# Page places dealt anew, and another order of instructions in the merged stage of a two-layer hybrid decoder

**Trace summary.** How to read it: one execution, slowest core, us unless ns; L and a number is a source line. 1 busy time by engine, 2 the same in 40 slices (tenths; PEclk the granted TensorE clock), 3 DMA queues, 4 the chain that set the end, 5 groups by cost and what they waited for, 6 DMA issues and landing times.

```text
span 2019.8 us, 53406 instructions
## 1 busy us (share of the span) xinstructions
PE 1942.4 (96%) x22468; PEld 1805.6 (89%) x22468; DVE 1238.7 (61%) x2066; ACT 731.7 (36%) x1394; POOL 30.3 (2%) x143
## 2 busy tenths in 40 slices
PE   7999999998999999999999999999998999999997
PEld 7999888766799999999999988887677999999997
DVE  3475767778637666552255667687886386655423
ACT  3223434644534222232232234445535342222321
POOL 0000000000000000000000000000000000000000
PEclk9999899999999999999999998999998999999999
DMA  5225444143422332223332253432433223332332
GB/s 216 95 74 174 135 127 137 51 125 91 129 69 74 95 92 87 94 94 101 104 133 91 74 184 124 134 121 73 132 106 89 86 74 94 95 94 88 99 98 89
DMA packets 153010, 214.29 MB, mean 106 GB/s; under 512 B 18497, under 2 KB 118338, under 8 KB 151362
## 3 DMA queue, kind: packets, MB, share of 16 engines
q1 hardware_dynamic: 134050, 200.38, 31.6%
q10 hardware_dynamic: 18720, 10.49, 1.7%
HBM read 202.58 MB, written 16.59 MB: 109 GB/s over the span
## 4 chain that ended last, share of the span: by engine, by line
PE 74%; DVE 16%; ACT 4%; issue 2%; ACTq 1%; DMA 1%; DVEq 0%; SPq 0%
PE ps L893 18%; PE ps L895 18%; PE ps L894 18%; PE ps L1280 3%; DVE arena L2158 1%; DVE arena L2149 1%; DVE arena L2111 1%; PE ps L1251 1%; ACTq L762 1%; PE ps L914 1%; PE ps L1147 1%; PE ps L1244 1%; PE ps L1158 1%; PE ps L1265 1%; PE ps L915 1%
## 5 line engine op out<-in xcount | busy, mean ns | idle before, releaser
L895 PE MATMUL ps<-hm_hi,ring_lo 128*128 128x260 f32 x1568 | 445.3, 284 | 0.0
L1839 DVE TENSOR_TENSOR ring_lo<-ring,ring_hi 128x1024 fp32r<-128x1024 f32 x133 | 162.9, 1225 | 307.4 <-ACT ring_hi L1440 305.2
L893 PE MATMUL ps<-hm_hi,ring_hi 128*128 128x260 f32 x1040 | 297.0, 286 | 4.6 <-DVE hm_lo L1846 4.6
L895 PEld LDWEIGHTS ps<-hm_hi,ring_lo 128*128 128x128 f32 x1568 | 297.7, 190 | 0.0
L894 PE MATMUL ps<-hm_lo,ring_hi 128*128 128x260 f32 x1040 | 295.7, 284 | 0.0
L1440 ACT ACTIVATE ring_hi<-ring 128x1024 fp32r<-128x1024 f32 x133 | 140.9, 1060 | 326.1 <-DMA ring<-in_w 312.7
L893 PEld LDWEIGHTS ps<-hm_hi,ring_hi 128*128 128x128 f32 x1040 | 197.9, 190 | 7.1 <-issue 7.1
L895 PE MATMUL ps<-hf_hi,ring_lo 128*128 128x260 f32 x704 | 198.9, 283 | 0.0
L895 PE MATMUL ps<-in_hi,ring_lo 128*128 128x260 f32 x704 | 198.8, 282 | 0.0
L894 PEld LDWEIGHTS ps<-hm_lo,ring_hi 128*128 128x128 f32 x1040 | 198.0, 190 | 0.0
L1839 DVE TENSOR_TENSOR ring_lo<-ring,extra_hi 128x1024 fp32r<-128x1024 f32 x65 | 79.6, 1225 | 156.0 <-ACT extra_hi L1440 154.9
(11 more groups left out here) (442 smaller groups left out, 4501.9 us busy)
## 6 DMA issues: line engine op xcount, KB each, us to landing
ring<-in_w SPq DMA_DIRECT2D x202, 512.0 KB, 3.6
extra<-in_kv_cmp SPq DMA_DIRECT2D x96, 128.0 KB, 2.3
arena<-in_kv_cmp SPq DMA_DIRECT2D x80, 128.0 KB, 2.4
slot<-in_kv_cmp SPq DMA_DIRECT2D x80, 128.0 KB, 2.6
out_win_old<-in_win SPq DMA_DIRECT2D x16, 511.0 KB, 4.3
arena<-in_k_sel SPq DMA_DIRECT2D x72, 64.0 KB, 1.9
extra<-in_k_sel SPq DMA_DIRECT2D x72, 64.0 KB, 1.9
slot<-in_v_sel SPq DMA_DIRECT2D x72, 64.0 KB, 2.0
```

What stands on the lines that cost most here:

```text
L893: mmul(out, wh, hi[:, k, cols], start=(k == 0), stop=False)
L895: last = mmul(out, wl, hi[:, k, cols], start=False, stop=(ci == len(chunks) - 1 and k == k1 - 1))
L1839: v.tensor_tensor(w_low(l, n), ring[:, (N_CHUNK * l + n) % RING, :], w_high(l, n), SUB).then_inc(S["w_lo"], 1)
```

**Timings so far.**

| | before |
|---|---|
| median of 3 runs | 2019.38 us (2017.97 to 2021.36) |
| the profiled execution, its own time | 2021.66 us |
| its span | 2019.8 us |
| mean granted TensorE clock | 0.978 of full |
| busy: PE, PEld, DVE, ACT | 1942.4, 1805.6, 1238.7, 731.7 us |
| chain that ended last: PE, DVE, ACT | 74%, 16%, 4% |

**Task.**

```python
def layer_step(x, pos, nsa_fn, shift_prev, wkv_prev, conv_prev, lp):
    h = rms_norm(x, lp["norm_mix_pre"])
    proj = h @ lp["w_in"]
    q, kv_rows, win_rows, gates = nsa_project(proj[..., :NSA_PROJ], pos)
    o_nsa, win_state = nsa_fn(q, kv_rows, win_rows, gates)
    o_rwkv, shift_new, wkv_new = rwkv_time_mix(proj[..., NSA_PROJ:], shift_prev, wkv_prev, lp)
    mixed = jnp.concatenate([o_nsa.astype(x.dtype), o_rwkv.astype(x.dtype)], axis=-1) @ lp["w_out"]
    x = x + rms_norm(mixed, lp["norm_mix_post"])
    f, conv_new = conv_ffn(rms_norm(x, lp["norm_ffn_pre"]), conv_prev, lp)
    x = x + rms_norm(f, lp["norm_ffn_post"])
...
def nsa_sample(q, kv_rows, win_rows, gates, lp, past_kv, win_buf):
...
    kc = compress(full(0), lp["cmp_pe"][0], lp["cmp_w1"][0], lp["cmp_w2"][0])
    vc = compress(full(1), lp["cmp_pe"][1], lp["cmp_w1"][1], lp["cmp_w2"][1])
...
    o_cmp, o_sel = cmp_sel_attend(q, qpos, kc, vc, ksb, vsb)
    o_win = window_attend(q, qpos, win_all[:, :, 0], win_all[:, :, 1], kpos)
    o = combine_branches(o_cmp, o_sel, o_win, gates).astype(q.dtype)
...
def wkv_scan(r, decay, k, v, a, b, s0):
    def step(s, inp):
        r_t, w_t, k_t, v_t, a_t, b_t = inp
        sa = jnp.einsum('bhvk,bhk->bhv', s, a_t)
        s = s * w_t[:, :, None, :] + sa[..., None] * b_t[:, :, None, :] + v_t[..., None] * k_t[:, :, None, :]
        return s, jnp.einsum('bhvk,bhk->bhv', s, r_t)
```

**Change tried.** The three places are dealt anew: place 1 is now in the arena, where the compression weights of the projection stood, and place 2 in the high parts' ring. Units 0 and 1 are issued during the projection, unit 2 after its last chunk. The high part of the first output chunk goes to `fourth_hi`, which lies in place 0, and its split follows value unit 5 in place of 6. The recurrent step's `read` is cut into four list steps of 32 matmuls, `c_imp` into two. Four small matmuls on ones stand before the merged stage, and three of 512 columns, the thread `warm` (digit a), behind the attention's last unit. `ORDER` is another string throughout.

```diff
-("read", "PE", 4.0, "add"), ("yc", "DVE", 0.4, "read"),
+*((("read", j), "PE", 1.05, "add") for j in range(RJ)), ("yc", "DVE", 0.4, ("read", RJ - 1)),
...
-            for u in (0, 2, 1, *range(USLOT, N_UNIT))]
+            for u in range(N_UNIT)]
...
+def warm_thread(att):
+    return [(("warm", i, "ones"), "PE", 0.9, [att[-2][0]]) for i in range(WARM)]
-ORDER = ("700890878970970708817888789708007880778787077810808887888897898877011187077170817107181900008188198107881808882882877338238322"
...
+ORDER = ("700077897880870901788801788071088787087789907088788008887717180088710817071800889177108091071807170898108279788878283338"
...
-            if n in (FRONT, C_UP + FRONT):
+            if n in (FRONT, C_OUT, C_UP + FRONT):
                 return fourth_hi[:]
...
-        slots = [more(2048), nc.alloc_sbuf_tensor_at("slot2", [P, 2048], F32, offset=ring_base + 4 * RING * KB * P)[:], at(2048)]
+        slots = [more(2048), at(2048), nc.alloc_sbuf_tensor_at("slot2", [P, 2048], F32, offset=ring_base + 4 * RING * KB * P)[:]]
...
-        w1p = slots[2].rearrange("p (c k e) -> p c k e", c=2, k=STRIDE // 2)
+        w1p = slots[1].rearrange("p (c k e) -> p c k e", c=2, k=STRIDE // 2)
...
-                for i, u in enumerate((0, 2)):
+                for i, u in enumerate((0, 1)):
...
                 sp.dma_start(w2_in[l], I["w2_pairs"][l]).then_inc(S["w2s_ready"], 16)
+                load_unit(sp, mybir.EngineType.SP, l, 2)
                 sp.wait_ge(S["nsa_ready"], 1)
                 sp.dma_start(O["kv"][l].rearrange("p (a b) -> p a b", a=6), nsa[:, 4:NT, :]).then_inc(S["kv_stored"], 16)
-                load_unit(sp, mybir.EngineType.SP, l, 1)
...
+                turn_over(4)
                 pe.wait_ge(S["evac_a"], N_IN)
...
+                    elif side == "warm":
+                        pe.wait_ge(S["pt_ev"], len(UNITS))
+                        mmul(ps[:, 4, :], ones[:], K("scan"), start=True, stop=True)
...
-                            act.wait_ge(S["u_used"], U_SV + 7)
+                            act.wait_ge(S["u_used"], U_SV + 6)
                             split_w(C_OUT)
```

More of the change, by code:

```diff
@@ L68 @@
 FRONT = 3
+WARM = 3
 KEEP = 5
@@ L246, in step_thread @@
             ("rks", "DVE", 0.3, "rk"), ("left", "PE", 4.0, "rks"), ("scaled", "DVE", 2.4, "left"), ("right", "PE", 4.0, "scaled"),
-            ("decay", "DVE", 4.7, "pin", "scaled"), ("add", "DVE", 4.7, "right"), ("read", "PE", 4.0, "add"), ("yc", "DVE", 0.4, "read"),
+            ("decay", "DVE", 4.7, "pin", "scaled"), ("add", "DVE", 4.7, "right"), *((("read", j), "PE", 1.05, "add") for j in range(RJ)), ("yc", "DVE", 0.4, ("read", RJ - 1)),
             ("mean", "PE", 0.3, "yc"), ("msub", "DVE", 0.6, "mean"), ("var", "PE", 0.3, "msub"), ("vrec", "DVE", 0.9, "var"),
@@ L303, in sample_thread @@
     for name, engine, us in (("c_scores", "PE", 1.6), ("c_max", "DVE", 0.44), ("c_exp", "ACT", 0.6), ("c_weigh", "DVE", 1.0),
-                             ("c_same", "PE", 0.8), ("c_impt", "DVE", 0.8), ("c_imp", "PE", 2.6), ("c_top", "DVE", 3.9)):
+                             ("c_same", "PE", 0.8), ("c_impt", "DVE", 0.8)):
         put(name, 0, engine, us)
+    for h in range(2):
+        put("c_imp", h, "PE", 1.3)
+    put("c_top", 0, "DVE", 3.9)
     for h in range(2):
@@ L347, in load_thread @@
                 last_use[a[1]] = key
-    us = [0.0, 5.0, 0.0] + [0.6 * (n - ACT_PAGES if n == PAGES else n) + 1.3 if n > 1 else 4.5 for n in UNIT_DMAS[USLOT:]]
+    us = [0.0, 0.5, 4.5] + [0.6 * (n - ACT_PAGES if n == PAGES else n) + 1.3 if n > 1 else 4.5 for n in UNIT_DMAS[USLOT:]]
     return [(("load", u, "unit"), "SP", us[u], [last_use[u - USLOT]] if u >= USLOT else [])
-            for u in (0, 2, 1, *range(USLOT, N_UNIT))]
+            for u in range(N_UNIT)]
 def page_thread(smp):
@@ L363, in early_thread @@
 def early_thread():
[L365 to L374, removed]
+    return [(("early", 0, "whi"), "ACT", 1.15, [("smp", 5, "sel_v")]), (("early", 0, "wlo"), "DVE", 1.4, [("early", 0, "whi")])]
@@ new lines, in warm_thread @@
+def warm_thread(att):
+    return [(("warm", i, "ones"), "PE", 0.9, [att[-2][0]]) for i in range(WARM)]
+ORDER = ("700077897880870901788801788071088787087789907088788008887717180088710817071800889177108091071807170898108279788878283338"
+         "283227782288327288782727827977788278277883389227838282383887121789782178227977728288327718727882827817878891177188882812"
+         "218728978227217872183722892128872271728872787887287828274787882422487243878882842747988888973732227892732888233787827334"
+         "273828837282871238777228712887372778178178927162217821789172217788278811729872728722812277781278281272282822776827872847"
+         "493242846782824272326982273727367237924232738722742378231971727392371112277682121772728121971712211977262722782618728732"
+         "822928227288272782782882778262987224872868447822822722882996976824773272672772747823297633272878272327972376872277829234"
+         "772272274272222723727332273722764477874438577874a58488a7a84")
@@ L377, in merged_order @@
 def merged_order():
-    smp = sample_thread()
-    rows = (step_thread(), *rwkv_threads(), early_thread(), page_thread(smp), att_thread(), smp, load_thread(smp))
+    smp, att = sample_thread(), att_thread()
+    rows = (step_thread(), *rwkv_threads(), early_thread(), page_thread(smp), att, smp, load_thread(smp), warm_thread(att))
     at, order = [0] * len(rows), []
     for c in ORDER:
-        i = int(c)
+        i = int(c, 16)
         key = rows[i][at[i]][0]
@@ L1072, in one_step @@
                         last.then_inc(S["rs_mm"], 1)
[L1073 to L1079, removed]
+                    elif stage[0] == "read":
+                        j = stage[1]
+                        if j == 0:
+                            pe.wait_ge(S["rs_prep"], 4)
+                        for b in range(DEC):
+                            for r in HP:
+                                last = mmul(ps[r, 0, j * DEC + b:j * DEC + b + 1], ss[r, j, b, :], pr[r, j, SEQ + b:SEQ + b + 1], start=True, stop=True)
+                        if j == RJ - 1:
+                            last.then_inc(S["rs_mm"], 1)
                     elif stage == "mean":
@@ L1299, in sample @@
                     elif step == "c_imp":
[L1300 to L1303, removed]
+                        if n == 0:
+                            pe.wait_ge(S["ss_v"], V_AT["c_impt"])
+                        mmul(W[:, n * NSEL:(n + 1) * NSEL], impt[0:NCS, n, :, :].rearrange("p j r -> p (j r)"), K("hit", NCS), start=True, stop=True)
+                        for b in range(QD * n, QD * (n + 1)):
                             last = mmul(W[:, P + b * HEADS:P + (b + 1) * HEADS], vcs[0:NCS, b, :], pct[0:NCS, b * HEADS:(b + 1) * HEADS], start=True, stop=True)
-                        last.then_inc(S["ss_mm"], 1)
+                        if n == 1:
+                            last.then_inc(S["ss_mm"], 1)
                     elif step == "win_k":
@@ L1719, in _ @@
                         one_step(step)
+                    elif side == "warm":
+                        pass
                     elif side == "pages":
@@ L2311, in _ @@
                         one_step(step)
-                    elif side == "pages":
+                    elif side in ("pages", "warm"):
                         pass
```

**Forecast.** TensorE's order and clock were taken to bound the two merged stages, VectorE short stretches. Seam 1.5, head 3.5 and waits 1.5, less 1 for extra matmuls, over two layers gave 11 us: 2008.5 us, range 1994 to 2023.

**Outcome.** The edit saved 0.72% of the run time.

| | before | after |
|---|---|---|
| median | 2018.68 us (4 runs, 2015.48 to 2021.36) | 2003.39 us (4 runs, 2002.90 to 2011.26) |
| ratio after / before | | 0.9928, 95% interval 0.9915 to 0.9941 |
| span of the profiled execution | 2019.8 us | 2009.4 us (its own time: 2011.26 us) |
| mean granted clock in it | 0.978 | 0.985 |

A forecast was written before the change was run, and what follows sets the result against it.

The forecast's parts named there:

- the head: Start of each merged stage: `read` in four parts and another order let other work between, gaining 3 to 4 us a layer.
- waits elsewhere: Other parts of the merged stages: the new order should close perhaps 1.5 us of waits a layer.
- the seam before the output: Before each layer's output: warm matmuls let its first tile start faster, worth 1 to 2 us a layer; other waiting stays.
- the extra matmuls: Seven added in each layer: they cost under 2 us where they don't fill idle time; 1 us a layer in the sum.
- The earlier start of unit 1's pages: Ahead of the merged stage: brings little, since unit 1's issue already begins at 174.4 us, before that stage.
- The way to the other side: Merged stages: steps precede late inputs, adding 5 us of TensorE waits a layer while dips only move: 2029 us; slower 0.17.

**Why the prediction was right in its sum and wrong in its terms.**

The main cause is the new order of list steps behind the head of each merged stage; the head runs from the projection's last high product to the attention's second tile. With the earlier order put back and all else of the change kept, the kernel took 2017.66 us, 0.9986 of the kernel before; with the whole change 0.9928 in one comparison and 0.9952 in another, each against the kernel before beside it. So the order is worth 0.34% to 0.58%, 7 to 12 us, and the rest of the change, under the earlier order, 0.14%, some 3 us.

The traces show where. From the attention's second tile to `sel_new`, the samples' step that follows the selected keys, both layers together take 440.1 us before and 438.3 us with the earlier order in the changed kernel, and 426.3 to 428.0 us in all five traces of kernels with the new order there, for matmul counts within 0.4%. TensorE's idle time in it (length less busy time) fell from 19.7 and 19.5 us to between 11.9 and 12.6 us; the other part is a shorter busy time, 414.0 to 415.6 us against 420.4 and 418.8.

The time forecast, 2008.5 us in 1994 to 2023, held: 2003.39 us, and 2008.18 us when the change was measured again. That was partly luck, since the terms that made it up were mis-sized in opposite ways. Over both layers the prediction had 7 us for the head, 3 us for waits elsewhere and 3 us for the seam before the output, less 2 us for the extra matmuls. In two traces of the change the heads gave -1.7 and 1.6 us, the rest of the merged stage behind them 10.3 and 14.1 us, and what lies behind the output's first product 1.9 and 2.9 us (1078.6 us before, 1076.7 and 1075.7 us).

- *The head, 3 to 4 us a layer, for the recurrent step's `read` cut in four and other work between.* This step failed. The heads of both layers take 153.8 us before and 155.5 and 152.2 us in two traces of the change. With the earlier order put back for the head alone the ratio was 0.9933, that of the change. In one trace of the change the first layer's clock is 0.63 and 0.68 over 20 us there, where it was 0.63 and 0.69, and in the other 0.87 and 0.79: `read` went to other spots in the list, the dip stayed or grew shallower, and the heads of both layers together got at most 1.6 us shorter.
- *Waits elsewhere, 1.5 us a layer.* This was the main term, and it was several times as large. From the attention's second tile to the output's first product both layers together take 616.7 us before, 616.1 us with the earlier order in the changed kernel, and 606.4 and 602.6 us in two traces of the change. Of the 9.7 and 13.5 us below 616.1, 5.7 and 6.4 us are idle time of TensorE (33.3 us down to 27.6 and 26.9), and 4.0 and 7.1 us are a shorter busy time (582.8 down to 578.8 and 575.7 us) for slightly more matmuls; the granted clock of the stretch rose from 0.98 to 0.99 and 1.00. Over the program, what the scan's pair products and doublings and the attention's transposes waited for VectorE fell from 16.5 us before, and 16.4 with the earlier order in the changed kernel, to 9.0 and 8.8 us in the two traces of the change.
- *The seam before the output, 1 to 2 us a layer for warm matmuls.* Against the kernel without the seven extra matmuls, one trace of the change has 19 more matmuls in the first 20 us of the first layer's output, about 2 us, and none more in the second's. Without the extra matmuls the ratio was 0.9905 (0.9888 to 0.9921), so no benefit shows in the time. Part of the seam is waiting anyway, as the prediction said: ahead of the output TensorE waits 3.3 us in each layer with the matmuls and 6.0 us without.
- *The earlier start of unit 1's pages brings little.* Right: with the earlier places put back the ratio was 0.9932. The reason given was a little off, for the issue at 174.4 us came with the merged stage's first matmuls (174.5 us in the chain before), not ahead of them.
- *The way to the other side, steps ahead of inputs that land later than assumed.* It happened, in part: TensorE's waits for pages of selected keys and values rose from 1.5 us to 6.7 and 5.9 us in the two traces of the change, some 5 us over both layers, where this rival had 5 us in each. The gain elsewhere was larger.

What the profile before did hold, and the prediction passed over, is that the rest of the merged stage was 616.7 us long with 38.8 us of TensorE idle in it; no single wait for another engine there was longer than 2.3 us (just before the output), but many short ones, and clock dips, made the sum.

How far the clock by itself carries the gain isn't settled. Two traces of the same changed kernel span 2009.4 us at a mean granted clock of 0.985 and 2001.8 us at 0.990, and its six timed runs go the same way, 2012.85 us at 0.985 to 2003.64 us at 0.990. The Trainium skill, "TensorE: Matmul & The Clock Gate", section "Terms", puts the cost of throttled time at the part of the clock withheld, half of that time at the half rate. By that the two traces differ by (0.015 x 2009.4) - (0.010 x 2001.8) = 10.1 us, an estimate; 7.6 us were measured. Between kernels the rule does worse. With the places and the extra matmuls but the earlier order, the median clock of the timed runs was 0.983 against 0.979 for the kernel before on the same chip, some 8 us by the rule, again an estimate, and the time fell by 0.14%, some 3 us; without the extra matmuls the clock was 0.985 and the span 2003.3 us, 6.1 us less than in the change's trace at that clock. That fits dips which lie partly over time in which TensorE waits, but no run isolated it.

**What to carry to other kernels.**

In a stage where several threads are woven into one order and TensorE has no wait over some 2 us, add up the idle time of the whole stage and look at its clock before putting the gain where the largest dip is. Test a new order by putting the old one back as a prefix of growing length: here a prefix through the head cost nothing and one through the middle cost everything, in part because the new second half didn't fit the old first. A cut at the same step in every trace then placed the gain, to within 2 us over the five traces that have it. And a higher mean clock isn't by itself a faster kernel: here extra matmuls, with the places, raised it by 0.004 under the earlier order and gave 0.14%.

**What the runs showed of the hardware that was not expected.**

The same kernel on the same chip spread over 9.2 us in six runs (2003.64 to 2012.85 us), in step with a mean granted clock of 0.990 to 0.985. In the two traces the difference lies partly in the first layer's head: 78.5 us at a clock of 0.87 and 75.3 us at 0.91, for the same instructions in the same order. So the dips are not the same from run to run, and one trace of such a kernel can lie 8 us from its median: the profiled execution of the change took 2011.26 us where the median was 2003.39.
